# Layer 0's first part in another order, and the first expert steps beside its queries

**Profiler page.** The page is one execution under the profiler, slowest core; times in us unless marked ns, Lnnn a source line. Parts: engine busy times, 40 slices in busy tenths (PEclk is TensorE's granted clock), DMA queues, the critical chain, the costliest instruction groups (busy, mean ns, idle before and its releaser), DMA issues.

```text
span 1928.0 us, 25073 instructions
## 1 busy us (share of the span) xinstructions
PE 1216.3 (63%) x9288; PEld 740.6 (38%) x9288; DVE 1224.4 (64%) x3079; ACT 723.8 (38%) x1937; POOL 722.0 (37%) x651
## 2 busy tenths in 40 slices
PE   6998865565667538866579556666666744444443
PEld 6896752242335306743238224443234500000000
DVE  4541548888755576466755675558765667767664
ACT  2322145534422335265433343237433334333322
POOL 2021025545433343334233443433433444544442
PEclk9999885677778858966689757877779855555555
DMA  5644389999999999999799999999999999999996
GB/s 198 196 142 158 129 314 399 419 399 421 420 417 419 418 421 391 417 418 404 303 363 416 419 420 418 418 420 409 371 420 418 419 421 422 421 421 421 421 421 287
DMA packets 115658, 720.74 MB, mean 374 GB/s; under 512 B 13424, under 2 KB 13552, under 8 KB 41296
## 3 DMA queue, kind: packets, MB, share of 16 engines
q0 software_dynamic: 82944, 604.02, 76.1%
q1 hardware_dynamic: 31584, 113.84, 16.0%
q10 hardware_dynamic: 1008, 1.29, 0.2%
HBM read 714.98 MB, written 4.12 MB: 373 GB/s over the span
## 4 chain that ended last, share of the span: by engine, by line
DMA 45%; PE 28%; DVE 16%; ACT 6%; issue 3%; POOL 1%; ACTq 0%; POOLq 0%; DVEq 0%
DMA sb_AR<-in_uv,sb_idx 42%; PE PS L1434 10%; DVE sb_AR L1016 7%; PE PS L1679 6%; PE PS L1656 2%; DMA sb_W<-in_w 2%; PE PS L1576 2%; PE PS L1699 2%; ACT sb_DG L581 1%; POOL sb_AR L518 1%; DVE sb_AR L1068 1%; ACT sb_gl L578 1%; PE PS L1820 1%; DVE sb_X L1008 1%; DMA sb_lq<-in_lq 1%
## 5 line engine op out<-in xcount | busy, mean ns | idle before, releaser
L518 POOL DMA_INDIRECT sb_AR<-in_uv,sb_idx x576 | 690.6, 1199 | 1033.4 <-PE PS L1679 899.8
L1016 DVE CUSTOM_DVE_ANT_0 sb_AR<-sb_AR 128x1024 f32<-128x1024 f32 x576 | 703.7, 1222 | 449.5 <-DMA sb_AR<-in_uv,sb_idx 444.6
L1679 PE MATMUL PS<-sb_AR,sb_DG 128*32 128x256 f32 x4608 | 511.9, 531 | 574.6 <-ACT sb_DG L581 553.1
L1679 PEld LDWEIGHTS PS<-sb_AR,sb_DG 128*32 128x32 f32 x4608 | 129.5, 130 | 888.5 <-ACT sb_DG L581 795.6
L578 ACT ACTIVATE sb_gl<-sb_dots 128x1 f32<-128x1 f32 x576 | 116.2, 202 | 869.7 <-DVE sb_dots L1016 868.3
L1434 PE MATMUL PS<-sb_hT,sb_W 128*128 128x160 f32 (+1 forms) x2304 | 346.1, 310 | 11.4 <-DMA sb_W<-in_w 5.6
L1434 PEld LDWEIGHTS PS<-sb_hT,sb_W 128*128 128x128 f32 x2304 | 322.1, 208 | 54.3 <-issue 25.4
L581 ACT ACTIVATE sb_DG<-sb_GR,sb_gl 128x32 f32<-128x32 f32 x576 | 185.1, 321 | 18.7
L578 ACT ACT_TABLE_LOAD x68 | 87.2, 1283 | 1.2
L563 ACT ACTIVATE sb_AR<-sb_Hn 32x1024 f32<-32x1024 f32 x72 | 75.8, 1053 | 1.5
L1656 PE MATMUL PS<-sb_W,sb_mixT 128*128 128x512 f32 x128 | 70.9, 681 | 6.3 <-DMA sb_W<-in_w 5.1
(11 more groups left out here) (357 smaller groups left out, 1191.8 us busy)
## 6 DMA issues: line engine op xcount, KB each, us to landing
sb_W<-in_w SPq DMA_DIRECT2D x192, 512.0 KB, 7.9
sb_AR<-in_uv,sb_idx POOLq DMA_INDIRECT x576, 16.6
sb_gB<-in_gains SPq DMA_DIRECT2D x7, 512.0 KB, 7.7
sb_mixT<-in_kc SPq DMA_DIRECT2D x2, 1024.0 KB, 15.0
sb_hT<-in_vc SPq DMA_DIRECT2D x2, 1024.0 KB
out_o_k<-sb_AR SPq DMA_DIRECT2D x1, 1152.0 KB, 9.5
sb_X<-in_x SPq DMA_DIRECT2D x2, 512.0 KB, 8.0
out_o_v<-sb_AR SPq DMA_DIRECT2D x1, 1024.0 KB, 14.5
```

Of the source, the lines that this page charges most:

```text
L518: g.indirect_dma_start(UV[:, sl, :], None, T[f"uv{layer}"], bass.IndirectOffsetOnAxis(ap=idx[:, c:c + 1], axis=0)).then_inc(S(f"uv_in{sl}" ...
L1016: v.tensor_tensor_reduce(UV[:, sl, 0:D], UV[:, sl, 0:D], Hrep[:, u % 2, :], 1.0, 0.0, ALU.mult, ALU.add, dots[:, sl:sl + 1]).then_inc(S("d ...
L1679: r = mm(PS[32 * q:32 * q + 32, 6 + u % 2, 0:256], DG[:, sl, :], UV[:, sl, o:o + 256], start=(c == 0), stop=(c == 31), skip_group_check=True)
```

**Starting point.**

| | before |
|---|---|
| median of 3 runs (lowest, highest) | 1928.5 us (1927.88, 1936.61) |
| the profiled execution | 1929.72 us, its span 1928.0 us |
| busy: TensorE, VectorE, ScalarE, GpSimd | 63%, 64%, 38%, 37% |
| bytes moved by DMA, of these gathers | 720.74 MB, 604.02 MB |

**Reference program.**

```python
# layer 0: mixer A (gated delta rule, 4 heads) and mixer B (LRU) share one input and one output projection
qkv, z, beta_l, alpha_l, xb, gb = split(rmsnorm(x) @ w_in)
q, k, v = split(silu(causal_conv(qkv, a_conv_w)));  q, k = l2norm(q), l2norm(k)
o  = rmsnorm(gated_delta_rule(q, k, v, g, beta, s0)) * silu(z)
xc = causal_conv(xb, b_conv_w) + b
ob = lru(xc, gates(xc)) * gelu(gb)                    # a scan over time
x  = x + concat(o, ob) @ w_out
# PEER after each layer: per row and head, 16 of 16384 experts
qry = rmsnorm(x) @ w_query                            # 8 heads x 2 halves of 128
s1, s2 = top16(qry[0] @ keys[0]), top16(qry[1] @ keys[1])
idx, gate = top16 of the 256 sums, softmax
x  = x + sum(gate * gelu(u_emb[idx] . h) * v_emb[idx])  # one row of u and one of v per expert
```

**Modification.**

**Order of part 0.** The blocks of xb come before those of z, so VectorE does all 16 convolutions in one row, four of them ahead of beta and alpha, and then the reciprocals. The sums for the l2 norm move to after blocks 12 and 15. ScalarE does not wait for all parameters before it empties the first transposes, and loads the table of the square root ahead of time (`root_table`) at the start and before the norm that follows part 0. The beta and alpha exponentials move from behind block 23 to behind block 19.

**Fills.** 20 instead of 24 stand in `mixer0`: 4 among the gates, 2 and 2 as before, 2 before `INV`, 8 in it (none in stages x2 and m3), 2 behind. The last four (xb of tile 1) run into banks 2, 3, 6 and 7: three behind the output projection, one between the transposes of tile 0 and of the sample.

**Output projection.** Its blocks come in the order 4 to 7 (LRU half), 0 to 3. The first stands ahead of the transposes of the normed output; only the fifth waits for that half. VectorE scans the LRU before it takes out the states, and GpSimd multiplies the LRU output before it computes the inverse roots. The root of the LRU (line 704) moves from stage x3 to x2.

**Queries and first steps.** After each query block comes only the sample's score. Tile 0's queries are kept in `SC`; their 16 scores follow the 16 blocks, with steps 0 to 6 between them by the plan (`put(0, ...)`, kind `ts`). The copies of `Hn` for unit 0 (`hrep`), the gates of group 0 and ScalarE's step 0 stand inside the query loop. Group 1 is picked in steps 3 to 9 instead of 0 to 7, and part 1 starts after step 7 instead of 3 (all of its plan moves by four steps).

```diff
+IN_A = list(range(12)) + list(range(16, 20)) + list(range(12, 16)) + list(range(20, 24))
+IN_B = list(range(16)) + list(range(20, 24)) + list(range(16, 20))
+LATE_B = 4
+OUT_A = (4, 5, 6, 7, 0, 1, 2, 3)
+STREAM = IN_A + IN_B[:-LATE_B] + [B_OUT0 + j for j in OUT_A] + IN_B[-LATE_B:] + list(range(B_OUT0 + 8, B_QKV)) \
+    + list(range(B_OUT0, B_QKV)) + 2 * list(range(B_QKV, NBLK))
+S_IN_B = [24 + j for j in range(24 - LATE_B)] + [56 - LATE_B + j for j in range(LATE_B)]
+BANK_B = [4 + j % 2 for j in range(24 - LATE_B)] + [2, 3, 6, 7]
+FILL_INV = (1, 1, 1, 1, 1, 1, 0, 1, 1, 0)
+    put(0, 0.4, (("ts", 16, 0.6),))
-    put(1, 3, (("sq", 1, 0), ("l2", 1, 3), ("qu", 8, 2), ...
+    put(1, 7, (("sq", 1, 0), ("l2", 1, 3), ("qu", 8, 2), ...
 # GpSimd: the two pieces change places, and the LRU product no longer waits for s_mm
             eng.wait_ge(S("hs"), 1)
             eng.wait_ge(S("inv_v"), inv_count(INV_V, len(INV) - 1, 1, 2))
-            eng.wait_ge(S("s_mm"), 2)
...
 # ScalarE, part 0
+            def root_table():
+                s.activation(tab, ident[:, 0:1], ACT.Sqrt)
+            eng.wait_ge(S("ident"), 1)
+            root_table()
             norm(0)
-            eng.wait_ge(par, 16 * 7)
             evac_hT(0)
...
-                if 2 <= bb < 14:
-                    post_conv(bb - 2)
-                if bb in (16, 17):
-                    for i in range(4 * (bb - 16), 4 * (bb - 16) + 4):
+                if 3 <= bb < 15:
+                    post_conv(bb - 3)
+                if bb in (14, 15):
+                    for i in range(4 * (bb - 14), 4 * (bb - 14) + 4):
                         l2_sqrt(i)
...
             mixer0(0, keep, ev_b)
-            assert evb[0] == 24
+            root_table()
             norm(2)
-            evac_hT(2)
+            ev_b(LATE_B - 1)
+            evac_hT(2, lambda: ev_b(1))
...
+            def queries0(upto):
+                def sample_half(gq):
+                    eng.wait_ge(S("ss_mm"), 8 * gq + 8)
+                    s.activation(SCS[:, 2 * gq:2 * gq + 2, :], psv(2 + gq, 0, 2), ACT.Copy).then_inc(S("scs"), 1)
+                for j in range(16):
+                    eng.wait_ge(S("blk"), S_Q[0] + j + 1)
+                    if j >= 4:
+                        eng.wait_ge(S("ss_mm"), j - 3)
+                    s.activation(QT[:, j % 4, 0:32], PS[:, 4 + j % 2, 128:160], ACT.Copy)
+                    s.activation(SC[:, j, :], PS[:, 4 + j % 2, 0:128], ACT.Copy).then_inc(S("qt"), 1)
+                    if 1 <= j < 5:
+                        hrep(0, j - 1)
+                    if j in (5, 6):
+                        silu4(j - 5)
+                    if j == 8:
+                        sample_half(0)
+                    if j == 11:
+                        gate_exp(0)
+                    if j == 14:
+                        run.upto(1)
+                sample_half(1)
+                for gq in range(2):
+                    upto("ts", 8 * gq + 7)
+                    eng.wait_ge(S("sc_mm"), 8 * gq + 8)
+                    for c in range(2):
+                        o = 8 * gq + 4 * c
+                        s.activation(SC[:, o:o + 4, :], psv(c, 0, 4), ACT.Copy).then_inc(S("sc"), 1)
 # VectorE
-                if m < PICK_LEAD:
-                    pick(1, 2 * m)
-                    pick(1, 2 * m + 1)
-                else:
+                for part in {3: (0, 1, 2), 4: (3, 4, 5), 5: (6, 7, 8), 6: (9, 10, 11), 7: (12, 13), 9: (14, 15)}.get(m, ()):
+                    pick(1, part)
+                if m >= PICK_LEAD:
...
 # TensorE
-                if bb in (15, 16):
-                    for i in range(4 * (bb - 15), 4 * (bb - 15) + 4):
+                if bb in (12, 15):
+                    for i in range(4 * (bb // 15), 4 * (bb // 15) + 4):
...
+                    if i in (1, 3, 5):
+                        fill(1)
+                fill(1)
-                fill(3)
...
-                    fill((1, 1, 1, 2, 1, 2, 1, 2, 1, 2)[st])
+                    fill(FILL_INV[st])
...
                 upto("mix")
+                if p == 0:
+                    eng.wait_ge(S("ev0b"), 24 - LATE_B)
+                    eng.wait_ge(S("mix_lru"), 1)
+                    eng.wait_ge(S("s1"), 1)
+                    eng.wait_ge(S("sfin"), 1)
+                    out_block(0, 0, 4)
...
             mixer0(0, keep, fill)
+            for n in range(1, 8):
+                if OUT_A[n] == 0:
+                    eng.wait_ge(S("mix_d"), 1)
+                out_block(0, n, OUT_A[n])
+            fill(LATE_B - 1)
+            transposes(2, lambda: fill(1))
+            hT_ready(2)
             eng.wait_ge(S("ev0b"), 24)
-            out_proj(0)
-            transposes(2)
...
+            def queries0(upto):
+                def sample_score(j):
+                    eng.wait_ge(S("qt"), j + 1)
+                    q, c = 32 * ((j // 2) % 4), j % 2
+                    mm(PS[q:q + 32, 2 + j // 8, 128 * c:128 * c + 128], QT[:, j % 4, 0:32], keysT[:, 0, c, :], start=True,
+                       stop=True, skip_group_check=True).then_inc(S("ss_mm"), 1)
+                for j in range(16):
+                    if j >= 2:
+                        eng.wait_ge(S("qt"), j - 1)
+                    block_fm(S_Q[0] + j, 4 + j % 2, 0, 160)
+                    if j >= 1:
+                        sample_score(j - 1)
+                sample_score(15)
+                for j in range(16):
+                    upto("ts", j)
+                    q, c = 32 * ((j // 2) % 4), j % 2
+                    if 8 <= j < 10:
+                        eng.wait_ge(S("sc"), c + 1)
+                    for k in range(4):
+                        r = mm(PS[q:q + 32, c, 128 * k:128 * k + 128], SC[:, j, 32 * k:32 * k + 32], keysT[:, 0, c, :],
+                               start=True, stop=True, skip_group_check=True)
+                    r.then_inc(S("sc_mm"), 1)
```

More of the change, by code:

```diff
@@ L507, in _ @@
                 .then_inc(S("mix_lru"), 1)
+            for i, bt in enumerate(BTS[0]):
+                l0, l1 = LOC[bt]
+                eng.wait_ge(S("o_ss0"), l1)
+                ch.link(g.tensor_scalar(ss[:, l0:l1], ss[:, l0:l1], 1.0 / 128, EPS, ALU.mult, ALU.add))
+                g.tensor_tensor(rstd[:, l0:l1], ss[:, l0:l1], mhalf[:, l0:l1], ALU.pow).then_inc(S("o_rs0"), 1)
             for m in range(NSTEP):
@@ L785, in queries @@
                         half_done(0)
-                    if mp == 0 and j in (9, 10):
-                        silu4(j - 9)
                 half_done(1)
-            queries(0, keep)
-            for r in range(4):
-                hrep(0, r)
             def pace(mp):
                 return lambda kind, j=0: run.upto(PLAN[mp, kind, j])
+            def queries0(upto):
[25 more added lines that the diff above has]
+                        s.activation(SC[:, o:o + 4, :], psv(c, 0, 4), ACT.Copy).then_inc(S("sc"), 1)
+            queries0(pace(0))
             def part1(upto):
@@ L1081, in _ @@
                 unit_qk(0, i)
-            for f in range(12, 16):
-                eng.wait_ge(S("ev0"), f + 4 + 1)
-                conv(0, f)
             eng.wait_ge(S("ba_exp"), 1)
@@ L1244, in mixer0 @@
                 r.then_inc(S("hs"), 1)
+                if p == 0:
+                    eng.wait_ge(S("s_mm"), 1)
+                    v.tensor_copy(S1, psv(1, 0, 4)).then_inc(S("s1"), 1)
+                    eng.wait_ge(S("s_mm"), 2)
+                    for h in range(4):
+                        r = v.scalar_tensor_tensor(out=S0[:, h, :], in0=S0[:, h, :], scalar=egls[:, h:h + 1],
+                                                   in1=PS[:, 0, 128 * h:128 * h + 128], op0=ALU.mult, op1=ALU.add)
+                    r.then_inc(S("sfin"), 1)
                 upto("on")
@@ L1413, in _, with transposes @@
             mm = t_.matmul
-            def transposes(k):
+            def transposes(k, between=lambda: None):
                 for i, t in enumerate(NORMS[k][1]):
+                    if i:
+                        between()
                     eng.wait_ge(S("Hn"), NORM_AT[k] + i + 1)
@@ L1484, in _, with out_block @@
             eng.wait_ge(S("l2_sqrt"), 8)
+            def out_block(mp, n, j):
+                i = S_OUT[mp] + n
+                landed(i)
+                for t in TILES[mp]:
+                    if t == 2:
+                        for q in range(4):
+                            r = mm(PS[32 * q:32 * q + 32, 4, 0:256], mixT[:, j, 128:160],
+                                   W[:, i % WSLOTS, 256 * q:256 * q + 256], start=(n == 0), stop=(n == 7),
+                                   skip_group_check=True)
+                    else:
+                        for half in range(2):
+                            r = mm(PS[:, 2 * t + half, :], mixT[:, j, COL[t]:COL[t] + 128],
+                                   W[:, i % WSLOTS, 512 * half:512 * half + 512], start=(n == 0), stop=(n == 7),
+                                   skip_group_check=True)
+                r.then_inc(S("blk"), 1)
```

(2 more changed lines are left out.)

146 lines of the change are left out of this document (62 added, 84 removed).

**Effect.** Change in run time: -2.5%.

| | before | after |
|---|---|---|
| median (lowest, highest), us | 1928.19 (1919.91, 1936.61), 4 runs | 1879.78 (1875.22, 1884.57), 4 runs |
| the profiled execution, its span | 1929.72, 1928.0 | 1875.22, 1873.1 |
| bytes moved | 720.74 MB | 720.74 MB |

The ratio is 0.9747 (0.9713 to 0.9781): 48.4 us less in the medians, 54.5 between the two profiled executions. The forecast was 41.1 less (1887, range 1876 to 1903). Timed a second time with other runs of before, the changed kernel came to 0.9766 (0.9741 to 0.979).

What follows compares the result with a forecast made beforehand. Bytes by rate bound the kernel from 300 us on; before that, the issue of the first gather at 250.48. Gains of 36.4 ahead of it and 4.7 behind, 41.1 of 1929.7, gave 1887 us as median, eight-in-ten range 1876 to 1903.

Steps and rivals of the forecast that it cites:

- the last term: Behind the first gather: DMA engines stay fed, 407 GB/s where the window had 359, 4.7 us less.
- Start, gates, queries: Ahead of the first gather: earlier block 0, 4.2 us less; gates with fills between, 0.9; shorter query loop, 8.5.
- Beta and alpha, norm sums, convolutions: Part 0's projection blocks: three TensorE waits removed by reordering, 1.8, 1.7 and 1.9 us less.
- `INV` and the output projection: Six fewer fills in `INV`, 9.5 us less; output projection starting right behind the last fill, 6.9 less.
- Norm and late fills: Between output projection and queries: late fills in TensorE's idle time and an early table load, 1.0 us less.
- Cost 0: Part 1's plan moves by four steps as a block: cost 0, between 0 and 10 us.
- the signs that the forecast named: Block 0 near 13.4, `INV` near 102, projection ending near 172, first gather near 214, no slice under 380 GB/s behind it.
- the second: ScalarE's and VectorE's waits fall further and slices at 314 and 399 GB/s fill: 1868 to 1879 us, chance 0.10.
- The third: `INV` with its gaps falls to 1.2 GHz, costing up to 37 us more, 1924 in the end; chance 0.04.
- The first rival: Head start kept only in part: `INV` copies, tile 0's scores before first steps, or weights; 1896 to 1912 us, chance 0.18.

Runs made afterwards that it cites:

- the delayed version: The changed kernel with 64 more 128x160 products on TensorE ahead of the queries, whose result nothing reads: median 1901.49 us.
- two versions with a small edit ahead of the first gather: The changed kernel with the output projection's old order, 1888.12 us; and with the sample's eighth score ahead of the ninth query block, 1880.13 us.
- the test with added products: The kernel before with eight more unread 128x128 products on TensorE behind each step from 213 to 234: median 1940.24 us, ratio 1.0077.

**Why the prediction was right, and where it was not.**

The picture held: bytes by rate behind the first gather, and a us of the first gather a us of the total (the delayed version). The rule of the Trainium skill against the last term ("DMA: Bandwidth & Descriptors", Specifications, 358 GB/s) stays refuted here, with 421 GB/s in the window that had 359. The median, 1879.78, is 7 below the 1887 of the forecast: inside the range of eight in ten, and just under the forecast's own range (1880 to 1896). The sum up to the first gather, 36.13 for 36.4, is closer than its terms, of which one was 2.0 short and two together 1.85 over: that is luck. In the second profile of the changed kernel the first gather came at 211.97, 38.5 less.

- *Start, gates, queries.* As worked out, within 0.2. In the queries' 8.5 stood 1.5 for the clock; the run with the query part undone shows 7.0 for the query part itself, and the 1.7 that the clock is worth come from the late fills.
- *Beta and alpha, norm sums, convolutions.* 5.4 forecast, 3.4 in the first profile: the waits are gone, but the first two blocks took 7.31 where before took 6.24, and the granted clock was 0.96 and 0.87 in the next 20 us, where before had 1.00. In the second profile the stage took 61.75, 6.1 less. The size was right; the clock of these blocks differed between the two profiles.
- *`INV` and the output projection.* 16.4 forecast, 18.25 measured. Most of the excess is the clock: the first 20 records of `INV` took 4.13 behind an idle 2.55 and take 2.50 now. The forecast had read these rows otherwise ("after idle times of 1.78 to 2.55 the records went on at full pace"), which holds behind the 1.78 and the 2.17 and not behind the 2.55. Of the projection's wait, "the first block can start right behind the last fill: 5.3" is about the right number. That it needs the order of the blocks is not borne out: with the old order and the squares of the norm early, all but about 1 of it is gone too. The move of the squares was an edit that I had not priced at all.
- *Norm and late fills.* 0.77 against 1.0. What I did not see is that the late fills are what holds the clock up for the query blocks, worth 1.7.
- *Behind the first gather.* The term that was mis-sized: 4.7, upper end 5.8, and 9.3 measured to 310 MB. Some 6.3 of it lie in the stretch that was priced, up to 60 MB: the window ran at 421 GB/s and not at the 407 that I took, so 5.9 would have been its price, and the first 10 us, which I had not counted, moved a little more as well. The rest comes behind it, most of it between 60 and 125 MB, and had no term. The plan's start, "Cost 0", may be part of it: alone it gives 3.5 in the trace of its own run, but that is one profile, whose median is not to be told from no change, and versions with the same plan differ by 2.8 in this stretch. I had bounded it by a loss of four steps and not by a gain.
- *Layer 1.* 6.5 and 7.5 more in the profiled executions, in step with the level of the sample's products. Whether this is the change's is open: both profiles of the changed kernel have it, two versions with a small edit ahead of the first gather do not, and the test with added products did not show it. The two profiled executions of the changed kernel were the fastest of their four and of their five runs, by luck, so the profiles say 54.5 to 56 and the medians 45 to 48; the 36.1 and the 9.3 alone make 45.4. The record has the mean granted clock of every execution: over the 41 of the kernel before that were timed beside these versions the time falls as it rises, from 1936.15 us at 0.728 to 1918.55 at 0.747 (correlation -0.79). That agrees with the clock as the cause of what varies by run, without saying in which stretch.

Of the signs that the forecast named, the first product of `INV` came at 104.38 where it said 102 (102.01 in the second profile), and the 10 us behind the first gather moved 344 GB/s, not 380 or more; the other starts came within 2 us of what it said. Behind the first gather the head start grew from 36.1 to 45.4 at the mark of 310 MB, where it said 41.

Of the rivals, the second had one of its reasons right: the slices behind the first gather, at 399 GB/s before, run at 420 and 421. The third (the thinner stages lose the clock) was wrong in its sign. Windows of before and of after around the waits:

```profile
110.00:120.00 10.00, 7.45 (x53) 7.26 (x52) 5.77 (x13) 1.43 (x4) 0.00 (x0) 0.83 0.24 73
170.00:180.00 10.00, 5.29 (x17) 2.20 (x20) 3.77 (x12) 1.57 (x11) 3.79 (x8) 0.73 0.26 79
200.00:210.00 10.00, 4.42 (x21) 3.92 (x22) 7.93 (x25) 4.65 (x9) 0.00 (x0) 0.59 0.12 47
```
```profile
100.00:110.00 10.00, 9.23 (x83) 9.04 (x82) 6.25 (x13) 3.12 (x11) 1.56 (x4) 1.00 0.51 168
170.00:180.00 10.00, 10.00 (x84) 8.55 (x82) 7.58 (x21) 3.90 (x10) 0.00 (x0) 1.00 0.71 229
180.00:190.00 10.00, 9.57 (x71) 8.67 (x70) 8.50 (x28) 3.63 (x10) 0.00 (x0) 1.00 0.63 202
```

In these windows, where fills cover the waits, the granted clock is 1.00. The first rival's score waits did occur (TensorE idled 5.96 in the first steps), beside full DMA engines (421 GB/s), so no cost shows.

Left open: the stretch from 480 to 510 MB took 74.4 to 80.3 in these profiles and 74.4 and 78.7 in the two of the changed kernel, so 3.9 of the first profiled pair are not the change's; whether the plan's start gives anything, and how; and whether the squares or the order took away the projection's wait.

**What to carry to other kernels.**

Where a stream is bound by bytes, price the prologue by when the first transfer goes out, and check it by marks of bytes moved: they show at once which part of a difference is early, which comes later and which differs between two profiles of one kernel. When filler work is taken out of a chain of waits, ask what it did for TensorE's clock, and put it where TensorE would idle. Price every order that changes on every engine: the waits of 3.55 and 1.16 ahead of the projection hung on GpSimd's roots, and these on ScalarE's queue; the order of the projection's own blocks, which the forecast had priced, added about 1.

**What the hardware showed that I had not expected.**

The same code ahead of the first gather ran up to 3.3 us apart (250.48, 251.25, 253.80), and TensorE's granted clock differed: from 30 to 40 us it was 1.00 in the first and 0.66 in the other two, and from 90 to 100 it was 1.00, 0.83 and 0.71. Farther on, eight products of the same shape took 1.92 or 1.06, as the clock had or had not come back. Two profiles of one kernel agreed in this (17.9 and 17.9, 12.3 and 12.3), while versions that differ only 650 us earlier did not; in the version with the query part undone it changed in the middle of one half. The Trainium skill ("TensorE: Matmul & The Clock Gate", Part 1) says that activity gives the full clock back. With products added to every step it did so for every product of the attention; but in the kernel before the rows from 938.00 on show the products of a whole half at the lower level, 9.69 us with no idle time between them, so here the measurement goes against so plain a rule.
